# A hybrid decoder layer on eight cores: the late modulation's weights are issued by another engine's queue

### What does this kernel compute?

```python
mod = jax.nn.silu(c) @ w_ada[l] + b_ada[l]                 # w_ada: 1024 x 6144
sh_m, sc_m, gt_m, sh_f, sc_f, gt_f = jnp.split(mod, 6, axis=-1)
h = rmsnorm(x, g_mix[l]) * (1.0 + sc_m) + sh_m             # early modulation
proj = h @ w_in[l]
... # MoBA attention (8 heads) and NSA attention (8 heads)
x = x + gt_m * (mix @ w_out[l])                            # late: gt_m
h = rmsnorm(x, g_ffn[l]) * (1.0 + sc_f) + sh_f             # late: sc_f, sh_f
gate, up = jnp.split(h @ w_gu[l], 2, axis=-1)
x = x + gt_f * ((jax.nn.silu(gate) * up) @ w_down[l])      # late: gt_f
```

### Which lines change?

GpSimd no longer issues `late` and `pair` transfers. The same 20 transfers, with the same sources, slots and completion semaphores, are issued by ScalarE at fixed points of its program. Each still waits for the same event as before; pair 2 and pair 3, which relied on GpSimd's own order, now wait on `s_R` and `s_bias`. GpSimd keeps the transfers of the bias tables, for which it now waits once on `s_used`.

```diff
--- before.py
+++ after.py
@@ -434,30 +434,13 @@
                                            [[16, TOK // 4], [4 * BVW, 4], [1, 4 * NEAR]])
                                    ).then_inc(s_nin, 16)
 
-            def late(h):
-
-                pool.wait_ge(s_used, h + 1)
-                pool.dma_start(late_slot(h), ada_l[h]).then_inc(s_al[h], 16)
-
-            def pair(i):
-
-                if i in (0, 1):
-                    pool.wait_ge(s_lc, (2, 7)[i])
-                elif i >= 4:
-                    pool.wait_ge(s_lc, 2 * i + 2)
-                pool.dma_start(PAIR_AT[i % 4], ada_p[i]).then_inc(s_ap[i % 4], 16)
-
-            late(0)
             pool.wait_ge(s_bvs, 1)
             for c in range(4):
                 pool.dma_start(bvd[:, c, 0:BVW - c, :], bvs[:, c:BVW, :]).then_inc(s_bvd, 16)
 
-            for h in range(1, 8):
-                late(h)
+            pool.wait_ge(s_used, KD)
             pool.wait_ge(s_bvd, 64)
             near_in(0)
-            pair(0)
-            pair(1)
 
             pool.wait_ge(s_ev1, 3)
             nc.gpsimd.tensor_copy(Kst[:, :, :, SEQ // 2:KW], Kst[:, :, :, 0:KW - SEQ // 2]).then_inc(s_R, 1)
@@ -467,12 +450,9 @@
                     win = view(Kst[:, g, kv, :], [[1, CL // 2], [CS // 2, NC]])
                     pe_ = view(par[:, C_PE + 16 * kv:C_PE + 16 * kv + 16], [[1, CL // 2], [0, NC]])
                     nc.gpsimd.tensor_tensor(R[:, kv, :, g, :], win, pe_, ALU.add).then_inc(s_R, 1)
-            pair(2)
 
             pool.wait_ge(s_bias, 1)
             near_in(1)
-            for i in range(3, 12):
-                pair(i)
 
         @block.scalar
         def _(act):
@@ -494,6 +474,17 @@
             nc.scalar.activation(xst[:, 0, :], ps[2][:, 0:4], ACT.Sqrt, bias=eps[:, :], scale=1.0 / D
                                  ).then_inc(s_xstd, 1)
 
+            def late(h):
+
+                act.wait_ge(s_used, h + 1)
+                act.dma_start(late_slot(h), ada_l[h]).then_inc(s_al[h], 16)
+
+            def pair(i):
+
+                act.wait_ge(*((s_lc, (2, 7)[i]) if i < 2 else (s_R, 5) if i == 2 else (s_bias, 1) if i == 3 else
+                              (s_lc, 2 * i + 2)))
+                act.dma_start(PAIR_AT[i % 4], ada_p[i]).then_inc(s_ap[i % 4], 16)
+
             def w_high(w):
                 act.wait_ge(*raw_sem(w))
                 if w >= 2:
@@ -508,6 +499,7 @@
             act.dma_start(wglS[:, :, :], wgl).then_inc(s_gl, 16)
             act.dma_start(w2S[:, :, :, :], w2).then_inc(s_w2, 16)
             for kk in range(KD):
+                late(kk)
                 act.wait_ge(s_t, kk + 1)
                 s_ = sh[:, kk:kk + 1]
                 nc.scalar.activation(hhi[:, kk, :], tb(kk), ACT.Identity, bias=s_).then_inc(s_hhi, 1)
@@ -517,6 +509,7 @@
                     act.wait_ge(s_bvp, 2)
                     nc.scalar.activation(xof[:, :], ADA[:, :], ACT.Copy)
 
+            pair(0)
             act.wait_ge(s_mcol, KD)
             for a in range(2):
                 act.dma_start(grow[64 * a:64 * a + 1, :], gain[a:a + 1, :]).then_inc(s_gff, 16)
@@ -540,6 +533,7 @@
                 i.then_inc(s_ev1, 1)
 
             act.wait_ge(s_lc, 6)
+            pair(1)
             for t in range(4):
                 if t < 3:
                     act.wait_ge(s_pp, 3 + t)
@@ -594,12 +588,15 @@
             w_high(KD + 5)
             kT_out(0)
             w_high(KD + 6)
+            pair(2)
             act.wait_ge(s_used, I_Q + 4)
             nc.scalar.activation(qn, Q_BANK[:, :], ACT.Copy)
             nc.scalar.activation(qsq, Q_BANK[:, :], ACT.Square).then_inc(s_qev, 1)
             kT_out(1)
             w_high(KD + 7)
             bias_fill(0)
+            pair(3)
+            pair(4)
             act.wait_ge(s_qss, 1)
             nc.scalar.activation(small[:, 8:16], small[:, 0:8], ACT.Sqrt, bias=eps[:, :], scale=1.0 / DH
                                  ).then_inc(s_qst, 1)
@@ -607,6 +604,7 @@
             w_high(KD + 8)
             kT_out(3)
             w_high(KD + 9)
+            pair(5)
 
             def phase2_out(t):
                 if t < 3:
@@ -630,11 +628,14 @@
 
             for t in range(4):
                 phase2_out(t)
+                if t == 1:
+                    pair(6)
             w_high(2 * KD + 2)
             w_high(2 * KD + 3)
 
             act.wait_ge(s_lc, 8)
             bias_fill(1)
+            pair(7)
             w_high(2 * KD + 4)
             k_std(1)
             w_high(2 * KD + 5)
@@ -644,8 +645,10 @@
 
             act.wait_ge(s_bias, 2)
             nc.scalar.activation(hidn[:, :], MISC[:, 0:256], ACT.Gelu_apprx_tanh).then_inc(s_gelu, 1)
+            pair(8)
             w_high(2 * KD + 6)
             w_high(2 * KD + 7)
+            pair(9)
             act.wait_ge(s_kcs, 1)
             nc.scalar.activation(kcw[:, 1, :], MISC[:, 416:416 + NC], ACT.Sqrt, bias=eps[:, :],
                                  scale=1.0 / DH).then_inc(s_kcst, 1)
@@ -666,6 +669,7 @@
                 act.wait_ge(*((s_pp, 9 + t) if t < 3 else (s_pw, N_KV)))
                 nc.scalar.activation(VA[:, t, :], P3_BANK[t][:, :], ACT.Copy).then_inc(s_ev3, 1)
 
+            pair(10)
             kT_out(4)
             expo(0)
             kT_out(5)
@@ -677,6 +681,8 @@
                 if t == 2:
                     act.wait_ge(s_cm, 1)
                     nc.scalar.activation(cm[:, :, :], cm[:, :, :], ACT.Exp).then_inc(s_cx, 1)
+                if t == 3:
+                    pair(11)
                 if t == 7:
                     act.wait_ge(s_pvA, 1)
                     for a in range(2):
```

### Where does the old version spend its time?

How to read it: one execution, slowest core, us unless ns; L and a number is a source line. 1 busy time by engine, 2 the same in 40 slices (tenths; PEclk the granted TensorE clock), 3 DMA queues, 4 the chain that set the end, 5 groups by cost and what they waited for, 6 DMA issues and landing times.

```text
span 261.7 us, 3396 instructions; the slowest of 8 cores (260.2 to 261.7 us)
## 1 busy us (share of the span) xinstructions
PE 228.4 (87%) x1316; PEld 134.6 (51%) x1316; DVE 126.7 (48%) x224; ACT 91.1 (35%) x182; POOL 25.9 (10%) x42
## 2 busy tenths in 40 slices
PE   0569999989979999899999997998999999856664
PEld 0146777667845568565687654442333334333332
DVE  0536677757436895864674878513891000100002
ACT  1914223322832349696125754751300000000000
POOL 5004000003000653100000000000000000000000
PEclk9999999999999999999999999999999999999999
DMA  6999999999999999999999999999999999999971
GB/s 171 297 332 342 302 340 328 336 324 324 304 325 329 355 339 328 310 364 315 302 324 342 338 342 343 346 342 353 338 347 338 348 296 319 353 339 343 348 273 51
DMA packets 16307, 83.66 MB, mean 320 GB/s; under 512 B 2157, under 2 KB 2830, under 8 KB 8868
## 3 DMA queue, kind: packets, MB, share of 16 engines
q1 hardware_dynamic: 12552, 65.42, 75.6%
q0 software_dynamic: 3200, 17.63, 20.0%
q10 hardware_dynamic: 540, 0.40, 0.6%
HBM read 83.12 MB, written 0.33 MB: 319 GB/s over the span
## 4 chain that ended last, share of the span: by engine, by line
PE 60%; DMA 23%; DVE 7%; ACT 6%; issue 2%; ACTq 0%; SPq 0%; DVEq 0%
PE ps L1073 19%; PE ps L1370 13%; DMA ringn<-dn_dram 12%; DMA main<-ada_e_dram 9%; PE ps L1084 3%; PE ps L1237 3%; PE ps L1290 3%; PE ps L1028 3%; DMA par<-cols_dram 2%; PE ps L1148 2%; PE ps L1094 2%; DVE rsb L734 2%; PE ps L1157 2%; PE ps L1175 1%; PE ps L1186 1%
## 5 line engine op out<-in xcount | busy, mean ns | idle before, releaser
L1073 PE MATMUL ps<-whi,hhi 128*128 128x512 f32 x96 | 40.0, 417 | 1.2 <-ACT VB L620 1.2
L1073 PE MATMUL ps<-whi,hlo 128*128 128x512 f32 x96 | 37.7, 392 | 0.0
L1073 PE MATMUL ps<-wlo,hhi 128*128 128x512 f32 x96 | 37.5, 391 | 0.0
L502 ACT ACTIVATE whi<-wraw 128x512 fp32r<-128x512 f32 (+1 forms) x20 | 14.2, 712 | 28.8 <-PE ps L1073 19.7
L1073 PEld LDWEIGHTS ps<-whi,hhi 128*128 128x128 f32 x96 | 18.0, 188 | 11.9 <-issue 6.1
L764 DVE TENSOR_TENSOR wlo<-wraw,whi 128x512 fp32r<-128x512 f32 (+1 forms) x20 | 17.0, 851 | 13.9 <-ACT whi L502 13.9
L1073 PEld LDWEIGHTS ps<-whi,hlo 128*128 128x128 f32 x96 | 18.0, 188 | 4.2
L1073 PEld LDWEIGHTS ps<-wlo,hhi 128*128 128x128 f32 x96 | 18.1, 188 | 3.1
L782 DVE SCALAR_TENSOR_TENSOR acc_l<-ring_a,silc,acc_l 128x1024 f32<-128x1024 f32 x12 | 16.5, 1376 | 1.1 <-DMA ring_a<-ada_l_dram 0.6
L782 DVE SCALAR_TENSOR_TENSOR acc_l<-ringe,silc,acc_l 128x1024 f32<-128x1024 f32 x12 | 15.4, 1281 | 2.2 <-DMA ringe<-ada_p_dram 1.7
L1006 DVE TENSOR_TENSOR actn<-ps,sil 128x512 f32<-128x512 f32 (+1 forms) x3 | 1.9, 647 | 29.2 <-ACT sil L710 29.2
(11 more groups left out here) (202 smaller groups left out, 391.8 us busy)
## 6 DMA issues: line engine op xcount, KB each, us to landing
main<-ada_e_dram SPq DMA_DIRECT2D x8, 1024.0 KB, 21.5
ring_a<-ada_p_dram POOLq DMA_DIRECT2D x6, 1024.0 KB, 15.0
ringe<-ada_p_dram POOLq DMA_DIRECT2D x6, 1024.0 KB, 12.1
main<-wq_dram SPq DMA_DIRECT2D x4, 1024.0 KB, 28.0
main<-w_dram SPq DMA_DIRECT2D x4, 1024.0 KB, 15.7
main<-wo_dram SPq DMA_DIRECT2D x4, 1024.0 KB, 21.3
ringz<-gu_dram SPq DMA_DIRECT2D x4, 1024.0 KB, 27.6
main<-gu_dram SPq DMA_DIRECT2D x4, 1024.0 KB, 21.9
```

Source lines behind the costliest of these rows:

```text
L502: nc.scalar.activation(split(0, w), raw_slot(w), ACT.Copy).then_inc(s_whi, 1)
L1073: mm = MM(bank[:, :], H[h][:, kk, P * t:P * t + P], split(p, w)[:, c0:c0 + 512], start=(kk == 0 and i == 0), stop=(kk == KD - 1 and i == 2))
```

### How fast was the old version?

| | |
|---|---|
| time, median of 3 (lowest to highest) | 264.12 us (263.97 to 264.65) |
| the profiled execution's own time | 263.49 us |
| its span on the slowest core (all cores) | 261.7 us (260.2 to 261.7) |
| busy: PE, DVE, ACT, POOL | 87%, 48%, 35%, 10% |
| bytes moved per core | 83.66 MB at 320 GB/s |
| granted TensorE clock, lowest to highest core | 0.997 to 1.000 |

### What was expected?

The prediction took the kernel to be bound by transfers, with all 16 DMA engines as good as fully busy where the change acts. Its sum: 264.1 + 0 from the bytes + 0 from the issues = 264.1 us, range 262.6 to 265.9.

### Did it help?

Run time went up by 1.9%.

| | before | after |
|---|---|---|
| time, median | 264.38 us | 269.20 us |
| ratio, with its 95% interval | | 1.019 (1.015 to 1.023) |
| the profiled execution's own time | 263.49 us | 271.81 us |
| its span on the slowest core (all cores) | 261.7 us (260.2 to 261.7) | 269.8 us (260.7 to 269.8) |
| granted TensorE clock, lowest to highest core | 0.997 to 1.000 | 0.972 to 0.987 |

The kernel is 1.9% slower, and it moves the same 83.66 MB. The median before is here of four executions, and the profiled execution after is the slowest of its four (268.51 to 271.81 us).

A forecast was written before the change was run, and what follows sets the result against it.

The forecast's parts named there:

- a software queue costs the engines no more than a hardware one: Moving about 16 MB from q0 to ScalarE's q10: 0.88 and 0.87 MB per cent of engine span, so 0 us added.
- the early transfers would be issued up to 2 us later: ScalarE reaches early transfers between its own operations, up to 2 us later; their readers are not at the chain's end.
- a backlog of tens of microseconds: At the DMA engines: a last transfer of 32.28 us, more than 10 MB of backlog at 331 GB/s, should hide delays.
- ScalarE's issues hide: 20 issues, about 0.37 us each, some 7 us on mostly idle ScalarE; TensorE's second phase perhaps 0.7 us later; 0 added.
- Its strongest way to a slower kernel: ScalarE's stream held several times for 1 us or more, TensorE falling behind beyond the backlog: 266 us; slower had 0.29.

### Why was the prediction wrong?

The prediction was 264.1 us, within 262.6 to 265.9 us, and 44% for no change. Measured were 269.2 us, 1.9% more than before. The main cause is that the 8 single slices of the late modulation reach VectorE later when ScalarE issues them. With these slices issued as early as GpSimd had issued them, and all 20 transfers still on ScalarE's queue, 72% of the loss was gone on the same chip (1.008 instead of 1.029 times the time before). On the slowest core TensorE fell 9.8 us behind: 4.3 us through slice 0, 1.1 us at the start of the second phase, behind slice 7 (the last of the single slices), 3.2 us through the low clock that followed, and 1.2 us at two issues of pairs. That was more than the backlog of transfers covered, and the transfer engines idled for 6.1 us between 90 and 106 us.

- The prediction held that a software queue costs the engines no more than a hardware one, so the bytes add nothing: right, nearly. With only the 12 pairs (12 MiB) on the other queue the kernel took 1.004 times the time before. The Trainium skill says much the same: by "DMA: Bandwidth & Descriptors", section "Issuing engines are not separate DMA queues", DMAs issued from several engines run on the same 16 DMA engines, and issuing from several at once only saves sequencer time. The runs agree within 0.4% for the pairs and 0.8% for all 20.
- It held that the early transfers would be issued up to 2 us later and that their readers are not at the end of the chain, and put the delay at nothing: this is the step that failed. Slice 0 was issued 2.4 us later and VectorE's addition for it started 6.4 us later (36.86 us against 30.45 us), as the slice stood behind two loads (96 and 128 KB, in rows of 1 KB or less) on its new queue. With the slice moved ahead of the two, on the same queue, the time from issue to use fell from 15.2 us to 10.9 us, and VectorE's wait from 6.16 to 0.75 us. By the Trainium skill, "DMA: Bandwidth & Descriptors", section "Queues, rings and completion order", each DMA engine consumes the descriptors of one ring in ring order; the trace agrees, since only the order of three issues was turned. And the reader is on the path: the addition stands in VectorE's program ahead of the next step of the early modulation, and TensorE went on at 38.48 us, 0.3 us behind the end of the addition. Before, VectorE waited for slice 0 on two cores of eight, 0.3 and 1.6 us, so the slice was nearly late already; VectorE's waits would have told that.
- It held that a backlog of tens of microseconds hides such delays: this failed as well. The 32.28 us of backlog were read at 222 us. The transfers into `main` that were issued between 76 and 103 us took 14.7 to 17.3 us from issue to landing before the change, and 6.2 to 9.7 us after it. TensorE's delay of 8 to 9 us there used up much of it. Cores on which TensorE was about 5 us behind or less lost next to nothing: core 3 of the changed kernel was 4.4 us behind, its engines' share from 90 to 106 us was 0.92 instead of 0.62, and its span was 260.7 us, that of a core before the change.
- What the forecast did not have: TensorE's clock. Behind the wait at the start of the second phase the granted clock was 0.63 from 81 to 90 us, a mix of 2.4 and 1.2 GHz, and a group of eight matmuls took 2.77 us instead of 1.91 us. Over two groups the delay grew from 5.4 to 8.7 us. The fall belongs to that start and not to slice 0: with slice 0 put back on GpSimd seven of eight cores had it too, and with slice 0 alone moved none had it.
- It held that ScalarE's issues hide, 20 of about 0.37 us: nearly, and not everywhere. Two of them took 1.02 us between copies that TensorE waits for, and its delay grew there by 0.9 to 1.4 us. They may be the 0.4% that the pairs alone cost.
- Its strongest way to a slower kernel was a ScalarE held up by its queue or by waits. The longest hold by VectorE's additions in the trace is 3.2 us, ahead of pair 9 near 146 us, and ScalarE's next operand from TensorE came 3.8 us after the issue, so it cost nothing. What counted was VectorE, held by data. A slower kernel had 29%, the way to it was not named.

How the loss divides: with slice 0 alone on ScalarE's queue, behind the two loads, the kernel took 266.67 us against 263.83 us (one time, 1.1% more), with a longer stall than in the change. With slice 0 alone put back it took 1.010 times the time before, where the change had 1.019 on another chip, so slice 0 is about half of the loss, and by the trace most of the rest arises at the start of the second phase. As only the delay beyond some 5 us counts, the parts do not add up like prices. When the slices are issued, and behind what, is thus the greater part, and which queue carries them is not. What remains with early slices is 0.8%; moving the pairs alone cost 0.4%, on another chip, and the rest is open. The part of the clock falls by themselves was not isolated either, nor why the change cost 1.9% on one chip and 2.9% on another.

### What carries over to other kernels?

Before a transfer goes to another engine's queue, look for the reader that waits for it in order, and for what already stands in the new queue: a slice that was just in time becomes late by the issue's delay plus all that is ahead of it. A backlog of transfers hides only the delay that it covers in the stretch where the delay arises, so read issue to landing there and not at the end, and hold against it the sum of all delays of the stage: here some 5 us were covered, and the delays came to 9.8 us. And an engine with its own chain of waits reaches an issue at a place in its program, which should be put by when the data is needed: ahead of the next compute instruction that waits, and ahead of loads that nobody needs yet.

### What did the runs show of the hardware?

- TensorE's delay of 8 to 9 us, gathered from 35 us on, showed as transfer engines idle for 0.38 of 16 us between 90 and 106 us, though their share was 0.97 or more from 38 to 90 us. Where the delay was about 5 us or less, the span did not grow.
- A 512 KB slice landed 9.7 to 10.9 us after its issue over eight cores when it was first in its queue, and 14.4 to 15.7 us behind two loads of 224 KB together (on another chip; on a third, 8.9 to 10.0 us and 14.3 to 15.4 us). The difference is far more than 224 KB would take at the 331 GB/s of the whole core, which is 0.7 us.
- TensorE's granted clock fell behind waits of 2.0 to 3.6 us ahead of the second phase on seven cores of the kernel after, and stayed at 1.00 on the eighth, which waited 1.9 us, on one core that waited 2.0 us with slice 0 put back, and on all cores of the kernel before, which waited 1.3 to 1.8 us. On the slowest core it was 0.85 from 78 to 82 us, 0.50 from 82 to 86 us and 0.80 from 86 to 90 us.
